# The overflow table of a mixture of experts, made behind the first pair of the loop instead of ahead of it

**Profiler page.** The page is one execution under the profiler, slowest core; times in us unless marked ns, Lnnn a source line. Parts: engine busy times, 40 slices in busy tenths (PEclk is TensorE's granted clock), DMA queues, the critical chain, the costliest instruction groups (busy, mean ns, idle before and its releaser), DMA issues.

```text
span 1460.8 us, 21715 instructions
## 1 busy us (share of the span) xinstructions
PE 1436.3 (98%) x8480; PEld 733.5 (50%) x8480; DVE 604.9 (41%) x1041; ACT 329.7 (23%) x478; POOL 90.5 (6%) x194
## 2 busy tenths in 40 slices
PE   9999999999999999999999999999999999999997
PEld 7878788888893433333333333333333333333333
DVE  4443665447256323343233333323343233334327
ACT  6164776336130101011010110100111010101113
POOL 0011110000000000000000000000000000000000
PEclk9999999999999999999999999999999999999999
DMA  9011153323549999999999999999999999999995
GB/s 351 5 59 59 58 202 116 131 104 116 222 150 362 369 403 390 412 397 408 408 408 408 396 409 406 405 408 401 410 407 410 407 408 410 400 410 407 409 415 226
DMA packets 96411, 463.15 MB, mean 317 GB/s; under 512 B 8369, under 2 KB 8402, under 8 KB 63602
## 3 DMA queue, kind: packets, MB, share of 16 engines
q1 hardware_dynamic: 91442, 451.92, 78.1%
q0 software_dynamic: 3328, 9.44, 2.3%
q10 hardware_dynamic: 1600, 1.21, 0.3%
HBM read 456.26 MB, written 7.34 MB: 317 GB/s over the span
## 4 chain that ended last, share of the span: by engine, by line
PE 84%; DMA 13%; DVE 1%; SPq 1%; ACT 1%; issue 0%; DVEq 0%; ACTq 0%
PE psum L1186 25%; PE psum L694 18%; DMA ring<-in_w_gu 13%; PE psum L1262 12%; PE psum L1194 8%; PE psum L1154 4%; PE psum L1271 3%; PE psum L1245 2%; PE psum L920 2%; PE psum L878 2%; PE psum L734 2%; PE psum L1145 1%; PE psum L1031 1%; PE psum L866 1%; PE psum L891 1%; PE psum L1165 0%
## 5 line engine op out<-in xcount | busy, mean ns | idle before, releaser
L1186 PE MATMUL psum<-ring,MIX 128*64 128x512 f32 x2048 | 458.9, 596 | 6.4 <-DMA ring<-in_w_gu 6.0
L1186 PEld LDWEIGHTS psum<-ring,MIX 128*64 128x64 f32 x2048 | 140.8, 137 | 293.4 <-issue 288.3
L2411 DVE TENSOR_TENSOR X<-X,psum 128x1024 f32<-128x1024 f32 x60 | 73.3, 1221 | 262.5 <-PE psum L1154 245.1
L694 PE MATMUL psum<-ring_split,H_hi 128*128 128x512 f32 (+1 forms) x448 | 131.0, 377 | 0.3 <-DVE VGb L1874 0.3
L1262 PE MATMUL psum<-ring,RGb 128*64 128x512 f32 x512 | 120.0, 601 | 0.0
L1194 PE MATMUL psum<-ring,MIX 128*32 128x512 f32 x1024 | 119.4, 597 | 0.0
L1262 PE MATMUL psum<-ring,A 128*64 128x512 f32 x512 | 117.6, 599 | 0.3 <-DVE X L2411 0.3
L1709 ACT ACTIVATE y_hi<-psum,KDb 64x512 fp32r<-64x512 f32 x62 | 42.4, 684 | 296.4 <-PE psum L1262 296.0
L2398 DVE TENSOR_SCALAR H<-psum,KDb 16x256 f32<-16x256 f32 x64 | 30.6, 478 | 162.0 <-PE psum L1262 161.3
L694 PEld LDWEIGHTS psum<-ring_split,H_hi 128*128 128x128 f32 x448 | 81.3, 188 | 15.3 <-DVE VGb L1874 0.6
L1695 ACT ACTIVATE VGb<-psum 128x1024 f32<-128x1024 f32 x16 | 16.4, 1026 | 297.8 <-PE psum L1186 297.8
(11 more groups left out here) (356 smaller groups left out, 1706.1 us busy)
## 6 DMA issues: line engine op xcount, KB each, us to landing
ring<-in_w_gu SPq DMA_DIRECT2D x128, 2048.0 KB, 22.1
ring<-in_w_down SPq DMA_DIRECT2D x128, 1024.0 KB, 21.4
ring<-in_w_in SPq DMA_DIRECT2D x4, 2048.0 KB, 8.6
ring<-in_w_out SPq DMA_DIRECT2D x2, 2048.0 KB, 7.7
ring<-in_w_mk SPq DMA_DIRECT2D x2, 2048.0 KB, 7.8
ring<-in_w_mv SPq DMA_DIRECT2D x2, 2048.0 KB, 8.1
ring<-in_w_mq SPq DMA_DIRECT2D x2, 2048.0 KB, 7.8
ring<-in_w_mo SPq DMA_DIRECT2D x2, 2048.0 KB, 8.1
```

The costliest lines, as they stand in the source:

```text
L694: ins = mm(dst, lhsT=lhs(a, k), rhs=rhs(b, k), start=n == 0 and j == 0, stop=n == KT - 1 and j == 2)
L1186: last = mm(psum[h:h + CS, SET[b][u], :], lhsT=xs[b][:, k, 0:CS], rhs=gu_w(c)[:, k2, a:a + 512], start=k == 0, stop=k == KT - 1)
L2411: v.tensor_tensor(X[:, i, :], X[:, i, :], psum[:, 6:8, :].rearrange("p a b -> p (a b)"), ALU.add)\
```

**Old kernel.**

| | before |
|---|---|
| median time of 3 runs | 1461.4 us |
| profiled execution: its own time, its span | 1462.58 us, 1460.8 us |
| TensorE (PE) matmul busy | 1436.3 us, 98% of the span |
| TensorE weight loads (PEld) busy | 733.5 us, 50% |
| VectorE (DVE) busy | 604.9 us, 41% |
| ScalarE (ACT) busy | 329.7 us, 23% |
| GpSimd (POOL) busy | 90.5 us, 6% |
| chain that ended last, shares | PE 84%, DMA 13%, DVE 1%, others 1% or less |
| mean granted TensorE clock | 0.998 of full speed |
| 499.4 to 561.4 us (the loop's first pass) | PE busy 62.00 of 62.00 us, 396 GB/s |
| 1058.0 to 1120.0 us (a later pass) | PE busy 61.06 of 62.00 us, 410 GB/s |

**Reference program.**

```python
def moe_ffn(h, ...):                      # h: 512 x 1024
    top_vals, top_idx = top_k(h @ w_router + b_router, 4)
    gates = softmax(top_vals)
    for each (token, expert e) picked:    # 2048 picks, sorted by expert
        gu = h[token] @ w_gu[e] + b_gu[e]                   # 1024 -> 2048
        gate, lin = min(gu[:1024], 7), clip(gu[1024:], -7, 7)
        act = (lin + 1) * gate * sigmoid(1.702 * gate)
        out[token] += gates[token, e] * (act @ w_down[e] + b_down[e])
y = rmsnorm(x + out) * g_final
```

**Patch.** The first pass of the loop is written out on TensorE and VectorE, and the loop starts at i = 2 there. The product that makes the overflow table, VectorE's copy of it and TensorE's wait for the copy now stand behind this written-out pair; GpSimd's wait stands ahead of its own loop. Five buffers move, so that what the product reads, and the constants of the copy, outlive the first pair. The load of the last norm's gain (g_fin) moves from ahead of the second item's weights to the end of the load queue, into a ring slot.

```diff
--- before.py
+++ after.py
@@ -252,8 +252,8 @@
         picks_upto = QGb[:, 808:936].rearrange("p (i e) -> p i e", i=TT)
         count = QGb[:, 936:968]
         neg_v0 = QGb[:, 968:972]
-        pad_row = QGb[:, 972:973]
-        neg_slot = QGb[:, 973:974]
+        pad_row = KDb[:, 1000:1001]
+        neg_slot = KDb[:, 1001:1002]
         b_rt = QGb[:, 976:1008]
         h3T = [RGb[:, 1024 * b:1024 * b + 1024].rearrange("p (k t) -> p k t", k=KT) for b in range(2)]
         pick_rhs = STb[:, 0:16 * 3 * E].rearrange("p (n c) -> p n c", n=16)
@@ -288,7 +288,7 @@
         pick_cap = QGb[:, 776:792]
         pick_past = QGb[:, 792:808]
         oh_over = RGb[:, 1536:2048].rearrange("p (n e) -> p n e", n=16)
-        over_slot = RGb[:, 0:16 * C].rearrange("p (n c) -> p n c", n=16)
+        over_slot = H[:, 3:6, :].rearrange("p a b -> p (a b)")[:, 0:16 * C].rearrange("p (n c) -> p n c", n=16)
 
         acc_f = KDb[0:C, COLS:2 * COLS]
         extra_row = KDb[0:C - CS, 2 * COLS:3 * COLS].bitcast(I32)
@@ -304,11 +304,11 @@
         iota_c = KDb[:, 488:488 + C]
         bonus = KDb[:, 568:600]
         x_rows = H[0:C, 0:2, :].rearrange("p a b -> p (a b)")
-        y_extra = H[0:C - CS, 2:4, :].rearrange("p a b -> p (a b)")
-        g_fin = H[:, 4:6, :].rearrange("p a b -> p (a b)")
+        y_extra = QGb[0:C - CS, :]
+        g_fin = ring[:, 2, 0:D]
         fl = MIX[:, :, :].rearrange("p a b -> p (a b)")
         xs = [fl[:, KT * CP * n:KT * CP * (n + 1)].rearrange("p (k c) -> p k c", k=KT) for n in range(2)]
-        over_rhs = fl[:, 2 * KT * CP:2 * KT * CP + 16 * 3 * MORE].rearrange("p (n c) -> p n c", n=16)
+        over_rhs = fl[:, KT * T - 16 * 3 * MORE:KT * T].rearrange("p (n c) -> p n c", n=16)
         gl_rows = [A[:, 0:1536], VGb[:, 0:1536]]
         gate_t = [A[:, 1536:2304], RGb[:, 0:768]]
         lin_t = [A[:, 2304:3072], RGb[:, 768:1536]]
@@ -634,7 +634,6 @@
             for c in range(2, 4):
                 load_down(0, c)
             sp.dma_start(bias_rows, b_down[0]).then_inc(s_bd, 16)
-            sp.dma_start(g_fin, g_final.rearrange("(a d) -> a d", a=1).broadcast_to([P, D])).then_inc(s_gfin, 16)
             for c in range(4):
                 sp.wait_ge(s_gused, c + 1)
                 load_gu(1, c)
@@ -667,6 +666,7 @@
                         sp.dma_start(sums_at_end[i], acc_dram[i * P:(i + 1) * P, :]).then_inc(s_x[i], 16)
                 sp.wait_ge(s_gused, 8 * pairs + 4 + c + 1)
                 sp.dma_start(last_down_w(c), down_rows(d, c)).then_inc(s_m[4 + c], 16)
+            sp.dma_start(g_fin, g_final.rearrange("(a d) -> a d", a=1).broadcast_to([P, D])).then_inc(s_gfin, 16)
             for n, (i, a, b) in enumerate(FINAL):
                 sp.wait_ge(s_fout, n + 1)
                 sp.dma_start(out[0, i * P:(i + 1) * P, a:b], xn[:, i, a:b]).then_inc(s_out, 16)
@@ -1304,16 +1304,18 @@
             rows_transpose(0, 0, True)
             gate_lin(1, 1, True)
             x_transpose(2, 0, False)
-            pe.wait_ge(s_over, 1)
-            for n in range(16):
-                last = mm(psum[0:C, SET[0][1], 0:3 * MORE], lhsT=over_slot[:, n, :], rhs=over_rhs[:, n, :],
-                          start=n == 0, stop=n == 15)
-            last.then_inc(s_overt, 1)
+
+            def overflow_table():
+                pe.wait_ge(s_over, 1)
+                for n in range(16):
+                    last = mm(psum[0:C, SET[0][1], 0:3 * MORE], lhsT=over_slot[:, n, :], rhs=over_rhs[:, n, :],
+                              start=n == 0, stop=n == 15)
+                last.then_inc(s_overt, 1)
+
             wait_emptied(pe, ("tgate",))
             wait_emptied(pe, ("gatesT",))
             down(0, 0, True, extra_to=R[0])
             rows_transpose(1, 1, True)
-            pe.wait_ge(s_overdone, 1)
             pe.wait_ge(s_items, 1)
             pairs = pe.value_load(pairs_less_1_i[0:1, 0:1], min_val=BASE_PAIRS - 1, max_val=MAX_PAIRS - 1) + 1
 
@@ -1335,7 +1337,10 @@
                 down(t, 0, False, spreads=True)
                 rows_transpose(t + 1, 1, True)
 
-            with pe.Fori(1, pairs) as i:
+            pair(1)
+            overflow_table()
+            pe.wait_ge(s_overdone, 1)
+            with pe.Fori(2, pairs) as i:
                 pair(i)
 
             t = small(pairs)
@@ -2433,7 +2438,6 @@
             overflow_rows()
             pairs = dve.value_load(pairs_less_1_i[0:1, 0:1], min_val=BASE_PAIRS - 1, max_val=MAX_PAIRS - 1) + 1
             xT_out(2, 0, False)
-            overflow_out()
             st = Steps(1)
             columns(st, 1, 1, 1, 1)
             dve.wait_ge(s_toki, 1)
@@ -2466,7 +2470,9 @@
                 slot_tokens(0)
                 slot_tokens(1)
 
-            with dve.Fori(1, pairs) as i:
+            pair(1)
+            overflow_out()
+            with dve.Fori(2, pairs) as i:
                 pair(i)
 
             xT_out(2 * pairs + 1, 1, False)
@@ -2626,11 +2632,11 @@
             pool.wait_ge(s_items, 1)
             rows_in(2, column(2), CS)
             g.iota(iota_tok, pattern=[[1, T]], base=0, channel_multiplier=0, **imp).then_inc(s_toki, 1)
-            pool.wait_ge(s_overdone, 1)
             rows_in(3, column(3), C)
             rows_add(0, 0)
             rows_in(4, column(4), CS)
             rows_add(1, 1)
+            pool.wait_ge(s_overdone, 1)
             pairs = pool.value_load(pairs_less_1_i[0:1, 0:1], min_val=BASE_PAIRS - 1, max_val=MAX_PAIRS - 1) + 1
             with pool.Fori(2, pairs) as i:
                 rows_in(2 * i + 1, column(2 * i + 1), C)
```

**Forecast.** TensorE was taken as the limit where the change acts. Wait 8.7 plus clock 1.5 minus give-back 5 made 5.2 us, on 1461.4 us giving 1466.6 us, range 1463.3 to 1470.

**Effect.** Run time went up by 0.68%.

The changed kernel took 1472.47 us, the median of 4 runs (1472.22 to 1473.4), against 1461.53 us for the kernel before in the same comparison (4 runs, 1461.2 to 1462.32). The ratio is 1.0068, with a 95% interval of 1.0056 to 1.0081: slower by 10.9 us, where 5.2 us had been forecast.

What follows compares the result with a forecast made beforehand.

Steps and rivals of the forecast that it cites:

- the table was free where it stood: Before the change, nothing waits on VectorE's 2.0 us copy of the overflow table, as TensorE already runs the next product.
- the move saves nothing of its 2.87 us: The table's 2.87 us of TensorE work only move behind the first pair; none of them is saved.
- VectorE would come to the copy only after its one-hot rows: Behind the first pair, VectorE copies after its one-hot rows end at 567.9 us; copy and signals done at 570.1 us.
- the late load of the last norm's gain costs nothing: The last norm's weights were not waited for, before or after the change: 0 us.
- The wait: Behind the first pair, TensorE stands still for VectorE's copy from 561.4 to 570.1 us: 8.7 us added.
- The clock: Idle TensorE loses its clock (0.50 in the last stretch); 1.5 us allowed for slow products after the stall.
- The give-back: Transfers fill every buffer during the stall, an estimated 5 us of lead; about 5 of 6.0 us later weight waits vanish.
- TensorE is the limit where the change acts: Where the change acts, TensorE passes from one expert to the next without a gap.
- The strongest way to the other side: Clock holds and all 6.0 us of weight waits vanish: 2.7 us left, 1464.1 us, within 0.2% (within: 0.16).

**Why the prediction was wrong.**

The direction was right; the size was off by a factor of two (5.2 us forecast, 10.9 us measured, outside the range up to 1470 us).

The main cause of the outcome is the place of VectorE's copy of the overflow table. It now stands behind VectorE's whole work of the first pair, so TensorE waits for it 9.05 us in front of the loop, and as no weight buffer is released in that time, the weight transfers, which set the pace of the later passes, stand still for 10.4 us. With the table, the copy and the wait put back ahead of the first pair, and all other parts of the change kept, the kernel took 1463.08 us against 1462.15 us before (ratio 1.0008, interval 0.9999 to 1.0017). No kernel was run in which VectorE's copy alone moves, ahead of its activation; that the copy's place makes the wait is read from VectorE's timeline, in which it works through the whole wait and takes up the copy last.

Point by point:

- That the table was free where it stood, that the move saves nothing of its 2.87 us, and that VectorE would come to the copy only after its one-hot rows: right. The copy was forecast to be done at 570.1 us and was at 571.8 us in an execution that was 1.7 us late before the change acts. That the late load of the last norm's gain costs nothing: right, no engine waited for it.
- The wait, forecast as 8.7 us: 9.05 us. Right.
- The clock, 1.5 us allowed: 1.8 us. The granted clock read 0.50 over 568 to 572 us, with TensorE idle since 563.1 us, and 0.51 over 572 to 576 us, where it resumed at 572.19 us; from the loop's first product to its transposes it took 15.70 us where 13.89 us are usual. With unread products filling the wait the clock stayed at 1.00 and the item took 13.89 us. 0.50 and 1.00 are the engine's levels of 1.2 and 2.4 GHz. The Trainium skill, "TensorE: Matmul & The Clock Gate", section "What's actually happening", says that the lower level is the default and that activity releases the throttle; the trace agrees here, with 0.51 in the window of the restart and 1.00 in the next.
- The give-back, forecast as 5 of the 6.0 us of later waits for weights: this is the step that failed. The prediction said that transfers go on during the stall until every buffer is full, and counted this as 5 us of lead, a figure worked out from no row. They did go on, but the ring of weight buffers was full within some 4 us of the end of the table's product, and then they stood. Between the first and the second pass of the loop TensorE was held up by 13.6 us (from -1.0 to +12.6 us against the kernel before) and the stream of weights by 10.4 us, so the ring took in 3.2 us of lead. The later passes got back 12.6 - 9.9 = 2.7 us, and the listed waits for weights went only from 6.0 to 5.3 us. The ring had little room, as near 560 us TensorE sets the pace and the ring runs nearly full: at 555 to 580 us in the kernel before a gate and lin load lands 15.3 us after its issue, against 24.6 us at 920 to 1100 us.
- Behind that lies what the prediction did not follow past the stall. Its reading that TensorE is the limit where the change acts holds: the first seven passes take 62.06 us each. But from the eighth on a pass takes 63.3 to 63.5 us, set by the transfers. The end of the run is therefore set by the weight stream, and there it counts how long the stream stands, not how long TensorE does. Runs that stop TensorE's use of weights for 9.05 us with unread products, with the table put back ahead of the first pair, show it: behind the first pair of the loop the kernel took 1469.37 us, with the stream standing 6.1 us; behind the seventh pass 1464.21 us, with the stream never standing, against 1462.15 us before. The early stop costs 5.2 us more than the late one of the same length.
- The sum with the measured terms is 9.05 + 1.8 - 2.7 = 8.2 us, which on 1461.4 us would give 1469.6 us, still inside the range. Of the 5.7 us by which the forecast fell short, the give-back makes 2.3 us, the wait and the clock 0.7 us together, and 2.7 us lie outside the prediction's terms: 1.7 us ahead of the first item and 1.0 us between pass 14 and the end. The 1.7 us come with a fall of the granted clock to 0.54 and 0.61 over 132 to 136 us, in code that the change leaves as it was; the other five profiled executions, the kernel with the table put back among them, read 1.00 there. Why it fell, and whether the medians hold some of it, stays open, as do the 1.0 us at the end and up to 0.9 us for the rest of the change.
- The strongest way to the other side (clock holds, all 6.0 us of waits vanish, 1464.1 us) failed in both its conditions. Where the transfers have work queued, its second half nearly holds: with the stop behind the seventh pass all but 1.2 us of the waits vanished.

**What to carry to other kernels.**

When one engine waits in a kernel that streams its weights, look first whether the stream stops too: a wait where the ring is full delays the stream, and a stream that sets the pace later gives none of its standstill back. The same stop where loads took over 20 us from issue to landing was nearly free (2.1 us for a stop of 9.05 us). Ahead of moving a small product behind other work, follow the engine that must take its result: its place in that engine's program order, here behind 9 us of activation and one-hot rows, is the price (9.05 us of wait). The Trainium skill, "Perfetto Trace Analysis", section "Optimization Strategy", notes that "Sometimes, kernels have multiple regimes, where the most-contended engine changes over time"; the trace agrees, with passes of 62.06 us set by TensorE and of 63.3 us set by the transfers in the same loop, and one share for the whole span (98% for TensorE) shows neither.

**What was not expected of the hardware.**

The waits in the profile's list understate what the transfers cost. They sum to 6.0 us in the kernel before, but its six passes from the eighth on lose 63.49 + 63.27 + 63.37 + 63.37 + 63.32 + 63.29 - 6 x 62.06 = 7.75 us, and the late stop got back 8.5 - 0.7 = 7.8 us, all of it: its passes behind the stop took 62.06 us again. Where the other 1.75 us lie is not shown. The distance of equal work in successive passes is the better measure of what can be had back.

TensorE reads as fully busy in every window around the early stop of 9 us, which unread products fill, while the kernel became 7.2 us slower; only the DMA share, down to 0.20, shows the loss.

The granted clock can fall while TensorE is busy: in one of the six profiled executions it read 0.54 and 0.61 over 132 to 136 us with TensorE busy all of that time, and the work behind it came 1.6 us later. One execution cannot show why.
